# Turnover between sublayers: the last x*y product is joined to its total on VectorE, the token factor is spread by transposes, the first h tile is made by two engines, and GpSimd makes both second low halves

### Which function is being tuned?

```python
def rmsnorm(x, g):
    y = x * lax.rsqrt(jnp.mean(x * x, axis=-1, keepdims=True) + EPS)
    return y * g

def pre_norm(x, mod, j, g):
    return rmsnorm(x, g) * (1 + mod_chunk(mod, 3 * j + 1)) + mod_chunk(mod, 3 * j)

def post_residual(x, out, mod, j, g, w):
    return x + w * mod_chunk(mod, 3 * j + 2) * rmsnorm(out, g)

def swiglu(h, w_in, w_out):
    gate, up = jnp.split(h @ w_in, 2, axis=-1)
    return (jax.nn.silu(gate) * up) @ w_out

# one layer; xp are the context tokens, xs (treated alike) the latent ones
xp = post_residual(xp, swiglu(pre_norm(xp, mod_p, 0, norm_pre[l, 0]), ffn_w_in[l, 0], ffn_w_out[l, 0]),
                   mod_p, 0, norm_post[l, 0], 0.5)
hp = pre_norm(xp, mod_p, 1, norm_pre[l, 1])
...
xp = post_residual(xp, op, mod_p, 1, norm_post[l, 1], 1.0)
xp = post_residual(xp, swiglu(pre_norm(xp, mod_p, 2, norm_pre[l, 2]), ffn_w_in[l, 1], ffn_w_out[l, 1]),
                   mod_p, 2, norm_post[l, 2], 0.5)
```

### What does the change do?

1. The product x*y of tile 7 was made on VectorE from the raw bank, and TensorE scaled it by CC and added it to the sum. VectorE now scales it as it multiplies, in two groups of tokens, and adds it to ROOT; TensorE sums ROOT alone, after the sums of the squares.
2. `spread` uses transposes in place of matmuls with the identity.
3. For tile 0 of the next sublayer, VectorE makes the high part of the 256 latent tokens and ScalarE that of the 128 context tokens. `low` of tile 0 stands directly behind `full` of tile 0.
4. Of the second loaded slot of the next weights, VectorE made the first low half and GpSimd the second. GpSimd now makes both.

```diff
@@ -316,6 +316,7 @@
         h_scaled = sem("h_scaled")
         h_full = sem("h_full")
         h_hi = sem("h_hi")
+        h_part = sem("h_part")
         h_ready = sem("h_ready")
         silu_done = sem("silu_done")
         gated = sem("gated")
@@ -588,15 +589,16 @@
                     for half in split_dve(pool, st, n, 8):
                         half()
 
-            def half_low(st):
-
-                pool.wait_ge(half_ready, 2 * stages[st]["m"] + 3)
-                split_dve(pool, st, 1, 8)[1]()
+            def second_low(st):
+
+                pool.wait_ge(half_ready, 2 * stages[st]["m"] + 2)
+                for half in split_dve(pool, st, 1, 8):
+                    half()
 
             first_splits("in0")
             pool.dma_start(LMASK[:], level_masks).then_inc(masks_landed, 16)
             pool.dma_start(WINDOW[:], window_mask).then_inc(masks_landed, 16)
-            half_low("in1")
+            second_low("in1")
 
             pool.wait_ge(masks_landed, 16 * 2)
             pool.wait_ge(h_ready, 16)
@@ -630,7 +632,7 @@
             pool.dma_start(ST, state_hgrn[0, 0].rearrange("w h k v -> k (w h) v")).then_inc(state_landed, 16)
 
             for s in range(2, 6):
-                half_low(f"in{s}")
+                second_low(f"in{s}")
 
 
         @block.scalar
@@ -724,7 +726,7 @@
                             open_cols_out(d // 2)
                         act.wait_ge(open_ready, d // 2 + 1)
                     act.wait_ge(h_scaled, 8 * s + d + 1)
-                    for g, (t0, t1) in enumerate(GROUPS):
+                    for g, (t0, t1) in enumerate(GROUPS[:1] if s and d == 0 else GROUPS):
                         a = act.activation(HH[:, d, t0:t1], TT[:, d % 2, t0:t1], ACT.Identity,
                                            bias=MOD[:, 24 * s + d, g:g + 1], scale=CA[:, s, d, g:g + 1])
                     a.then_inc(h_hi, 1)
@@ -1122,6 +1124,8 @@
             def low(s, d):
                 dve.wait_ge(h_full, 8 * s + d + 1)
                 dve.wait_ge(h_hi, 8 * s + d + 1)
+                if s and d == 0:
+                    dve.wait_ge(h_part, s)
                 dve.tensor_tensor(HL[:, d, :], TT[:, 2 + d % 2, :], HH[:, d, :].bitcast(F32),
                                   ALU.subtract).then_inc(h_ready, 1)
 
@@ -1147,7 +1151,7 @@
                 dve.wait_ge(y_added, 6 * s + d - 1)
                 dve.tensor_tensor(RSTD[:], RSTD[:], TT[:, 2 + d % 2, :], ALU.add).then_inc(y_added, 1)
                 dve.wait_ge(out_done, 4 + 8 * s + d + 1)
-                dve.wait_ge(xy_added, 6 * s + d - 1)
+                dve.wait_ge(xy_added, 7 * s + d - 1)
                 dve.tensor_tensor(TT[:, 0, :], X[:, d, :], OUT[:, d, :], ALU.mult).then_inc(xy_done, 1)
                 dve.wait_ge(xy_done, 8 * s + d + 1)
                 dve.tensor_tensor(ROOT[:], ROOT[:], TT[:, 0, :], ALU.add).then_inc(xy_added, 1)
@@ -1165,10 +1169,15 @@
 
                 add_terms(s, 6, OUT)
                 if s < 5:
-                    split_dve(dve, f"in{s + 1}", 1, 8)[0]()
-                if s < 5:
                     dve.wait_ge(out_sq, 8 * s + 8)
-                    dve.tensor_tensor(TT[:, 1, :], X[:, 7, :], cols3(bank[7]), ALU.mult).then_inc(xy_done, 1)
+                    dve.wait_ge(coef_ready, 3 * s + 3)
+                    for g, (t0, t1) in enumerate(GROUPS):
+                        x = dve.scalar_tensor_tensor(TT[:, 1, t0:t1], bank[7][:, t0:t1], CC[:, s, 7, g:g + 1],
+                                                     X[:, 7, t0:t1], ALU.mult, ALU.mult)
+                    x.then_inc(xy_done, 1)
+                    dve.wait_ge(xy_done, 8 * s + 8)
+                    dve.wait_ge(xy_added, 7 * s + 6)
+                    dve.tensor_tensor(ROOT[:], ROOT[:], TT[:, 1, :], ALU.add).then_inc(xy_added, 1)
                 one_over(0, 2 * s + 2)
                 if s == 5:
                     dve.wait_ge(rstd_done, 2 * s + 2)
@@ -1201,13 +1210,19 @@
                 dve.wait_ge(x_new, 8 * (s - 1) + 1)
                 scaled(s, 0)
                 dve.wait_ge(coef_ready, 3 * s + 2)
+                dve.wait_ge(h_scaled, 8 * s + 1)
+                t0, t1 = GROUPS[1]
+                dve.tensor_scalar(HH[:, 0, t0:t1], TT[:, 0, t0:t1], CA[:, s, 0, 1:2], MOD[:, 24 * s, 1:2],
+                                  ALU.mult, ALU.add).then_inc(h_part, 1)
                 full(s, 0)
+                low(s, 0)
                 for d in range(1, KD):
                     scale_y(s - 1, OUT, d)
                     add_y(OUT, d, 8 * (s - 1) + d + 1)
                     dve.wait_ge(x_new, 8 * (s - 1) + d + 1)
                     scaled(s, d)
-                    low(s, d - 1)
+                    if d > 1:
+                        low(s, d - 1)
                     if d == 1:
                         full(s, d)
                 low(s, KD - 1)
@@ -1638,14 +1653,19 @@
             def spread(B, at):
 
                 for t in range(TOKS):
-                    mm = pe.matmul(B[:, t * P:(t + 1) * P], STAT[:, at, t:t + 1].broadcast_to([P, P]), IDENT[:],
-                                   start=True, stop=True)
+                    mm = pe.transpose(B[:, t * P:(t + 1) * P], STAT[:, at, t:t + 1].broadcast_to([P, P]), IDENT[:])
                 mm.then_inc(row_bcast, 1)
 
+            def high_part(s, kk):
+
+                pe.wait_ge(h_hi, 8 * s + kk + 1)
+                if s and kk == 0:
+                    pe.wait_ge(h_part, s)
+
             def first_four(s):
 
                 steps = pe_four(pe, f"in{s}", [cols3(bank[b]) for b in range(4)], range(KD),
-                                lambda kk: pe.wait_ge(h_hi, 8 * s + kk + 1),
+                                lambda kk: high_part(s, kk),
                                 lambda kk: pe.wait_ge(h_ready, 8 * s + kk + 1), 1)
                 if s == 0:
                     open_piece(1)
@@ -1708,14 +1728,11 @@
                 sums(bank[0], ACC, one, lambda t: sum_at(t, 0), opens=True)
                 pe.wait_ge(y_added, 6 * s + 6)
                 sums(bank[0], RSTD, one, lambda t: sum_at(t, 1))
-                pe.wait_ge(xy_added, 6 * s + 6)
-                sums(bank[1], ROOT, one, lambda t: sum_at(t, 0), opens=True)
                 pe.wait_ge(out_sq, 8 * s + 8)
                 sums(bank[0], SQ[:, 1, :], lambda t: W7[:, group(t), :, :].rearrange("p k n -> p (k n)"),
                      lambda t: slice(2 * t * SUM_COLS, 2 * (t + 1) * SUM_COLS), closes=True).then_inc(stat_done, 1)
-                pe.wait_ge(xy_done, 8 * s + 8)
-                sums(bank[1], TT[:, 1, :], lambda t: CC[:, s, 7, group(t):group(t) + 1].broadcast_to([P, SUM_COLS]),
-                     lambda t: sum_at(t, 0), closes=True).then_inc(stat_done, 1)
+                pe.wait_ge(xy_added, 7 * s + 7)
+                sums(bank[1], ROOT, one, lambda t: sum_at(t, 0), opens=True, closes=True).then_inc(stat_done, 1)
                 pe.wait_ge(rstd_done, 2 * s + 2)
                 spread(bank[4], 1)
                 st = BETWEEN[s]
```

### What did one profiled run look like?

The page is one execution under the profiler, slowest core; times in us unless marked ns, Lnnn a source line. Parts: engine busy times, 40 slices in busy tenths (PEclk is TensorE's granted clock), DMA queues, the critical chain, the costliest instruction groups (busy, mean ns, idle before and its releaser), DMA issues.

```text
span 1637.7 us, 25604 instructions
## 1 busy us (share of the span) xinstructions
PE 1578.7 (96%) x10383; PEld 1529.6 (93%) x10383; DVE 1067.6 (65%) x1950; ACT 692.9 (42%) x1228; POOL 42.3 (3%) x48
## 2 busy tenths in 40 slices
PE   5999999999889989999999999999999999999999
PEld 4999999989778989999999999999999999999999
DVE  5677778774669887777764777776472876343332
ACT  4433334364654466333344633334363356333333
POOL 2000000001100000000000000000000000000000
PEclk9999999999999999999999999999999999999999
DMA  9765556567220245655554656555363335333321
GB/s 328 246 201 160 196 172 219 180 215 211 86 90 27 91 147 167 201 160 195 172 167 130 206 180 196 165 178 182 129 206 129 129 116 184 122 124 120 115 71 39
DMA packets 255685, 260.12 MB, mean 159 GB/s; under 512 B 6625, under 2 KB 253826, under 8 KB 255570
## 3 DMA queue, kind: packets, MB, share of 16 engines
q1 hardware_dynamic: 250528, 253.25, 47.8%
q0 software_dynamic: 928, 2.44, 0.6%
q10 hardware_dynamic: 4114, 2.84, 0.6%
HBM read 255.88 MB, written 2.62 MB: 158 GB/s over the span
## 4 chain that ended last, share of the span: by engine, by line
PE 84%; DVE 8%; ACT 3%; issue 3%; POOL 1%; DMA 1%; ACTq 0%; DVEq 0%; POOLq 0%
PE bank L440 25%; PE bank L441 24%; PE bank L442 24%; PE bank L462 1%; PE bank L1634 1%; ACT WH L395 1%; PE bank L464 1%; PE bank L463 1%; PE bank L1618 1%; DVE X L1162 1%; DVE WL L409 1%; DVE HL L1125 1%; DVE SUMS L1427 1%; POOL WL L409 1%; DMA MIX<-in_x_sample 1%
## 5 line engine op out<-in xcount | busy, mean ns | idle before, releaser
L409 DVE TENSOR_TENSOR WL<-RAW,WH 128x1024 fp32r<-128x1024 f32 (+1 forms) x335 | 400.5, 1198 | 469.9 <-ACT WH L395 469.2
L395 ACT ACTIVATE WH<-RAW 128x1024 fp32r<-128x1024 f32 (+1 forms) x344 | 357.7, 1044 | 623.5 <-PE bank L442 610.3
L440 PE MATMUL bank<-HH,WH 128*128 128x384 f32 x1664 | 566.3, 340 | 8.0 <-DVE WL L409 3.5
L441 PE MATMUL bank<-HL,WH 128*128 128x384 f32 x1664 | 560.4, 337 | 0.0
L442 PE MATMUL bank<-HH,WL 128*128 128x384 f32 x1664 | 560.3, 337 | 0.0
L440 PEld LDWEIGHTS bank<-HH,WH 128*128 128x128 f32 x1664 | 314.0, 189 | 12.6 <-issue 6.9
L441 PEld LDWEIGHTS bank<-HL,WH 128*128 128x128 f32 x1664 | 313.8, 189 | 0.0
L442 PEld LDWEIGHTS bank<-HH,WL 128*128 128x128 f32 x1664 | 313.7, 188 | 0.0
L440 PE MATMUL bank<-AH,WH 128*128 128x384 f32 x704 | 238.3, 339 | 0.0
L441 PE MATMUL bank<-AL,WH 128*128 128x384 f32 x704 | 236.6, 336 | 0.0
L442 PE MATMUL bank<-AH,WL 128*128 128x384 f32 x704 | 236.6, 336 | 0.0
(11 more groups left out here) (248 smaller groups left out, 1480.7 us busy)
## 6 DMA issues: line engine op xcount, KB each, us to landing
RAW<-in_ffn_w_in SPq DMA_DIRECT2D x88, 1024.0 KB, 5.1
RAW<-in_mod_w SPq DMA_DIRECT2D x72, 1024.0 KB, 5.1
RAW<-in_ffn_w_out SPq DMA_DIRECT2D x32, 1024.0 KB, 5.2
RAW<-in_ab_w_in SPq DMA_DIRECT2D x16, 1024.0 KB, 5.9
RAW<-in_ffn_w_out SPq DMA_DIRECT2D x16, 768.0 KB, 4.7
RAW<-in_cv_w_in SPq DMA_DIRECT2D x12, 1024.0 KB, 5.1
RAW<-in_ab_w_out SPq DMA_DIRECT2D x4, 1024.0 KB, 5.1
RAW<-in_cv_w_out SPq DMA_DIRECT2D x4, 1024.0 KB, 5.3
```

Of the source, the lines that this page charges most:

```text
L395: e.activation(WH[:, (2 * m + b) % 4, 0:nk, :], RAW[:, p, 0:nk, b * P:(b + 1) * P], ACT.Copy).then_inc(half_hi, 1)
L409: e.tensor_tensor(WL[:, k, 0:nk, :], RAW[:, p, 0:nk, b * P:(b + 1) * P], WH[:, k, 0:nk, :].bitcast(F32), ALU.subtract).then_inc(half_ready, 1)
L440: e.matmul(out, WH[:, k, kk, :], xh(kk), start=(first and kk == 0), stop=False)
L441: e.matmul(out, WH[:, k, kk, :], xl(kk), start=False, stop=False)
```

### What were the times without the change?

| what | value |
| --- | --- |
| time, median of 3 runs | 1641.01 us (1638.29 to 1641.59) |
| span of the profiled execution | 1637.7 us |
| TensorE (PE) busy | 1578.7 us, 96% |
| VectorE (DVE) busy | 1067.6 us, 65% |
| ScalarE (ACT) busy | 692.9 us, 42% |
| GpSimd (POOL) busy | 42.3 us, 3% |
| share of TensorE in the chain that ended last | 84% |

### What did the forecast say?

TensorE bounds the kernel and also waits for data around turnovers; 0.45 + 0.4 - 0.45 = 0.4 us per turnover, 2 us for five, plus 0.3 us for the very first spread, gave 1638.8 us, range 1635.5 to 1642.

### Did it help?

Run time went up by 1.0%.

The changed kernel took 1657.05 us (median of 4 runs, 1656.8 to 1657.12), against 1640.5 us for the kernel before (1638.29 to 1641.59). The ratio is 1.0104, with a 95% interval of 1.009 to 1.0119: slower by 16.5 us. The forecast was 1638.8 us, 2.2 us under the 1641.01 us that was known then. The profiled execution spans 1655.3 us (1637.7 before). TensorE is busy for 1585.0 us, still 96% of the span.

A forecast was written before the change was run, and what follows sets the result against it.

The forecast's parts named there:

- the very first spread: At the very first spread, ahead of the five turnovers: a gain of 0.3 us.
- GpSimd's extra low halves: In the turnovers, GpSimd's extra halves have several us before TensorE wants them; no cost was entered in the sum.
- The sum of the last product: In a turnover, TensorE's sum of ROOT would end near 327.5 instead of about 328.0, 0.45 us earlier.
- The second spread: On the chain to tile 1: three transposes should take half of the 0.93 us of six records, 0.4 us less.
- VectorE's extra piece of tile 0: On VectorE's way to tile 1: the high part of 256 tokens would cost about 0.45 us per turnover.
- the strongest way to the other side: GpSimd's doubled work slows VectorE's chain, or a half comes late: 1.5 us per turnover, 1646 us; slower by over 0.2%: 0.09.
- The work taken from TensorE: In the turnovers, the work taken from TensorE would mostly become idle time; no size was given.
- A gain at tile 1: After tile 1, VectorE and TensorE go at nearly the same pace, so a gain stays and nothing more is gained.

### Why was the prediction wrong?

The forecast was 1638.8 us against 1641.01, a gain of 0.4 us in each of the five turnovers and of 0.3 us at the very first spread; the kernel became 16.5 us slower (1657.05 against 1640.5). The step that failed is the one that let GpSimd's extra low halves cost nothing. The main cause is that VectorE is held by GpSimd. While GpSimd makes a low half of the next weights, which reads SBUF for 2.35 us, a VectorE operation with both operands in SBUF that begins meanwhile does not end before it. In the changed kernel two adds behind each mixer took 2.6 and 2.7 us in place of 0.56, TensorE stood idle for 3.7 us each time, and behind the even mixer it then worked for 8 us at half its clock (granted clock 0.50). These two turnovers alone account for 12.5 of the 16.7 us that the five turnovers gained in length. With GpSimd out of all turnovers 1.9 us of each are left, so about 8.7 of the 12.5 us go to the hold and what follows from it, an estimate.

Two runs show that either way into it is enough: more work on GpSimd, or a new add beside the work it had. With only GpSimd's part of the change in the kernel before, the time was 1659.3 us against 1640.2. With all of the change but that part, it was 1658.4 us: the new add behind the last product then fell beside the one half that GpSimd had always made, and took 2.15 to 2.71 us. With GpSimd out of all turnovers and its halves given to VectorE, every add took 0.56 us and the time was 1645.7 us against 1639.4: of the 16.5 us, 6.3 are left. With the transposes and the two-engine first tile alone, which leave the sums as they were, it was 1644.7 us against 1640.1. In the kernel before, GpSimd's one half found no such add beside it: VectorE had there the end of a product that reads PSUM, and small operations. Such a product was not held: with both halves on GpSimd in the kernel before it began 0.8 us after GpSimd and took 0.56 us.

It is GpSimd's reading that matters. With GpSimd busy for 2.66 us with writes alone, the adds beside it took 0.55 us. That run changed the kind of GpSimd's instruction together with its reads. The Trainium skill, in SBUF — State Buffer, section "Who interferes with whom", puts it down to the reads: a VectorE instruction with two SBUF inputs contends with a GpSimd instruction that reads SBUF, and not with one that only writes. The traces agree: 2.6 to 2.7 us beside a low half, 0.55 us beside writes, and 0.74 us for the new product, whose bank lies in PSUM, with or without GpSimd.

The steps of the prediction, one by one:

- The sum of the last product would end 0.45 us earlier, from a start of the product 0.3 us earlier, 0.7 us for it and 0.56 us for the add. The product behaved so (0.74 us). The add did not: 1.18 us in the first turnover, as it was held. TensorE's last sum then ended 3.77 us after the start of the last projection matmul, against 3.61 before: 0.16 us later in place of 0.45 earlier. Behind it an operation on three numbers per partition was held as well, for 0.81 us where it took 0.21 before. The first spread came 3.60 us after the last projection matmul, against 3.54 before. This term had the wrong sign, because its durations came from rows in which GpSimd did not run beside them.
- The second spread would take 0.4 us less as transposes. This was right: from its start to the next VectorE operation 0.63 us in place of 1.02, in the first turnover. Where the clock was down the transposes took 0.88 to 0.90 us, and little of that gain was left.
- The very first spread would give 0.3 us. It took 0.54 us in place of 0.93, 0.4 us less; on the clock of the trace the first turnover began 0.6 us earlier.
- VectorE's extra piece of tile 0 would cost 0.45 us on the way to tile 1. The mechanism was right and the size a little low: from the first `scaled` to the low part of tile 1 it was 5.59 us before and 6.16 us after, 0.57 us. So these two parts together lose 0.2 us in a turnover even when no add is held, and the run with them alone showed it: 27.4 us in place of 27.2 behind SwiGLU.
- GpSimd's extra halves would cost nothing, as they have several us before TensorE wants them. This is the step that failed. In the five turnovers TensorE never waited for a low half of GpSimd, so it was true of their deadline, and beside the point: the price was paid by VectorE while they were made. The prediction named this as the strongest way to the other side, at 1.5 us per turnover and 1646 us, and put the chance of slower at 0.09. The turnovers grew by 3.3 us on average. The timeline it was read from shows a SwiGLU turnover alone. Behind a mixer GpSimd could start far earlier, beside two adds on the critical path.
- The work taken from TensorE would mostly become idle time. It did, and that idle time was priced at nothing. With only the transposes and the first tile changed, TensorE was busy for 5.4 of 8 us behind the even mixer in place of 6.5, its granted clock over the next 8 us was 0.79 in place of 1.00, and that turnover grew by 1.6 us, 1.4 of it after the idle time.
- A gain at tile 1 would stay, with nothing more behind it. In the first turnover this held: from tile 1 to the last matmul of the first four tiles 14.68 us before and 14.67 after. Behind the convolution mixer the same stretch grew by 1.4 us, with a granted clock of 0.78 from 1372 to 1376 us.

What stays open is the split of the rest between the clock and the order. No run had the new add with every low half away from it and VectorE's work otherwise as in the kernel before, and none parted the transposes from the two-engine first tile.

### What carries over to other kernels?

Before work is given to an idle GpSimd, look at what VectorE does at the moments when it may start, in every stage in which it may start and not in one; in these traces an operation of VectorE with two SBUF operands waited for GpSimd's whole instruction where that one reads SBUF, and one that reads PSUM did not. The trace of before can show it in a small operation that lasts too long and ends as GpSimd ends. And taking work from TensorE in a stretch in which it waits for another engine gained nothing here, and behind the mixers it went with a lower clock.

### What did the runs show of the hardware?

A hold doesn't depend on the size of what is held: an operation on 3 elements per partition took 0.81 us in the changed kernel and ended with GpSimd's instruction. What is held depends on the operands: a reciprocal of 3 elements, with one operand in SBUF, took 0.16 us inside the same work of GpSimd, and so did an operation on 3 elements with one operand in PSUM. The kernel before had a mild case behind the convolution mixer, which the forecast had passed over:

```profile
1342.80 2.35 POOL L409 TENSOR_TENSOR WL<-RAW,WH 128x1024 fp32r<-128x1024 f32 x1 [148.83 <-DVE WL L409]
...
1344.60 0.56 DVE L1189 TENSOR_TENSOR STAT<-STAT 128x3 f32<-128x3 f32 x1
```

Line 1189 takes 0.56 us and ends 0.01 us after GpSimd; in the first turnover it took 0.21.

The granted clock also fell in one kernel and not in another after the same busy time. Within the convolution mixer TensorE is busy for 5.01 of 8 us in both kernels, with 29 matmuls; in the windows of before and of the changed kernel:

```profile
1296.90:1304.90 8.00, 5.01 (x29) 4.72 (x29) 7.62 (x15) 4.17 (x11) 0.00 (x0) 1.00 0.39 130
1304.90:1312.90 8.00, 8.00 (x47) 8.00 (x47) 7.72 (x21) 1.90 (x8) 0.00 (x0) 1.00 0.41 133
```

```profile
1305.60:1313.60 8.00, 5.01 (x29) 4.72 (x28) 7.62 (x15) 4.27 (x12) 0.00 (x0) 0.92 0.39 129
1313.60:1321.60 8.00, 8.00 (x32) 8.00 (x33) 7.72 (x21) 1.89 (x8) 0.00 (x0) 0.65 0.39 131
```

Before it stayed at 1.00; in the changed kernel it was 0.92 and then 0.65, and the stretch between these two turnovers took 125.24 us in place of 122.58. In the five kernels of the experiments it took 123.9 to 124.1 us, and the two windows show 0.95 to 0.99 and then 0.79 to 0.83. None of the parts of the change acts there. Why the clock fell in all of them and not in the profile of before can't be told from these runs.
